# Twelve key and value steps walked straight by ScalarE and VectorE, and the first attention scores one chunk later

## The chip, the cores and the metric

The kernel runs on one core of a Trainium2 chip. A core has five engines that run their own instruction lists and meet only at semaphores: TensorE (PE, matrix products), ScalarE (ACT), VectorE (DVE), GpSimd (POOL) and SyncE (SP, which here only starts transfers). The metric is the time of one execution on the device in microseconds, from launch to end. Lower is better.

## The reference, cut to what matters

One inference step of a decoder layer. The rows x (1024 prompt tokens and 64 sample tokens, 1024 features) are normed and multiplied by `w_in`; the first 2304 of its columns are queries, keys and values of 12 heads of 64. Queries attend to dilated windows of keys in three groups of four heads.

```python
xn = rmsnorm(x, norm_mix)
proj = xn @ w_in
q, k, v, cb, cc, ch, ga, gb = jnp.split(proj, [...], axis=-1)
att, kv_rows = dilated_attention(q, k, v, rel_bias, kv_bufs)   # per group: softmax(q k^T * SCALE + bias) v
...
return x, kv_rows, conv_state      # kv_rows: the new keys and values, token by token, are outputs too
```

So every key and every value is needed twice: with features on the partitions (for the scores) and token by token (for the weighted sums and for the outputs).

## The kernel before, in words

Products are made in three passes of a high and a low part (`xhi`, `xlo` of the rows; `wh`, `wl` of the weights), so that float32 accuracy is kept. The projection goes by steps of 128 columns of `w_in`. Steps 0 to 5 are queries, 6 to 11 keys, 12 to 17 values; steps 6 to 17 are the twelve key and value steps, numbered `kv` = 0 to 11. The 1088 tokens of a step are three chunks `c` (352, 368 and 368 tokens), each in its own PSUM bank 0 to 2, each of 8 x 3 = 24 matmuls (`chunk`, lines 764 to 766).

For each step:

- SP loads the weights into `wr` (two buffers); ACT makes the high part `wh` (`split_hi`, line 1312) and DVE the low part `wl` (`split_lo`, line 1842). PE's first chunk of a step waits for `wl`.
- ACT copies chunks 0 and 2 out of PSUM into `stg` (lines 1427, 1431, 1432), DVE chunk 1 (line 1940), and ACT starts the store of `stg` to `d_T` (line 1436).
- The step's `stg` is then turned by PE into token order: nine transposes in three groups (`turn`, line 831), four into bank 3, four into bank 4, one into bank 5. DVE copies banks 3 and 5 (lines 1925, 1927) and ACT bank 4 (line 1390) into `tm`, and ACT starts four or five stores of `tm` (lines 1398 to 1414: `token_major_store`).

PE has the twelve steps written out: each chunk of step `kv` is followed by one group of turns of step `kv - 1`. ACT and DVE have them as a hardware loop of two passes, `Fori(0, 2)`, of six steps. Inside a pass they take the turned copies of step `kv - 1` in step `kv`. The sixth step of a pass has no next step in the pass, so its copies and stores stand behind it, at the end of the pass (`token_major(i * 6 + 5, ...)`), ahead of everything of the next pass. In a pass the addresses and wait values of the pass number come from registers; the wait ahead of a step's first copy is `i * 18 + 3 * max(k - 1, 0)` turned groups, for the first step of the second pass 18, that is, all groups of the first six steps.

After the twelve steps PE goes on to `pair(0, 0, first=True)`: two heads of the first group with two more projection steps (`st0`, `st1`) beside them. There it makes chunk 0 of `st0`, then all three groups of turns of step 11, waits for their copies out of banks 3 to 5 (`tm_d` 24, `tm_a` 12), and writes the first scores into banks 3 and 4 (`scores(g, i, 0)`, line 885). `scores` is called four times; each call waits until DVE has taken the scores before it out of the banks (`s_d`; `bias_scores`, line 1971, which adds the bias and takes the row minimum). ACT then makes the exponentials (line 1466). In a pair ACT's order is: exponentials of scores 0, `split_hi` of `st1`, chunk 0 of `st0`, exponentials of scores 1; DVE's is: `bias_scores` 0, `split_lo` of `st1`, `bias_scores` 1, chunk 1 of `st0`, `bias_scores` 2.

Of the kernel before, what the change touches and what calls it, by code (L numbers as in the profile page):

```python
# [35 lines left out]
ds = bass.ds  # L36
# [3 lines left out]
KD = D // P  # L40
# [123 lines left out]
def above_zero(value):  # L164


    return not isinstance(value, int) or value > 0
# [12 lines left out]
def build(nc, x_p, x_s, ckv, state, w_in, w_att, w_conv, w_o, conv_w, conv_b, rel_bias, g_mix,  # L180
# [8 lines left out]
    xhi = at("xhi", [P, KD, TOK], RA, F32R)  # L189
    xlo = at("xlo", [P, KD, TOK], RA + 34816, F32R)  # L190
# [106 lines left out]
    d_T = scratch("d_T", [3, ATT_W, TOK])  # L297
# [11 lines left out]
    def sem(name):  # L309
        return es.enter_context(nc.semaphore(name))  # L310
# [16 lines left out]
    tm_pe, tm_a, tm_d = sem("token_major_turned"), sem("token_major_by_act"), sem("token_major_by_dve")  # L327
# [421 lines left out]
    def _(pe):  # L749
        def chunk(st_, nk, c, hi, lo, tile_wait=None, k0=0, k1=None):  # L750

            if k0 == 0:
                if c == 0:

                    pe.wait_ge(w_lo, st_.s + 1)

                if above_zero(st_.s):
                    pe.wait_ge(taken[c], st_.s)
            t0, n = CH[c]
            for k in range(k0, k1 or nk):  # L760
                if tile_wait:
                    tile_wait(k)
                a, b = hi[:, k, t0:t0 + n], lo[:, k, t0:t0 + n]
                pe.matmul(bank[c][:, 0:n], wh[st_.p][:, k, :], a, start=(k == 0), stop=False)  # L764
                pe.matmul(bank[c][:, 0:n], wh[st_.p][:, k, :], b, start=False, stop=False)  # L765
                last = pe.matmul(bank[c][:, 0:n], wl[st_.p][:, k, :], a, start=False, stop=(k == nk - 1))  # L766
            if k1 in (None, nk):
                last.then_inc(ready, 1)
# [153 lines left out]
        def turn_stats(g, i):  # L922
            pe.wait_ge(pt_a, i * 5 + (10 * g + 4))
            pe.transpose(bank[6][0:32, 0:P], st[:].rearrange("p h k -> p (h k)"), ident[:]).then_inc(pt_pe, 1)

        def pair(g, i, first=False):
            st0, st1 = (Step(S_PROMPT + 4 * g + p, (2, i)) for p in range(2))
            if first:
                chunk(st0, KD, 0, xhi, xlo)
                for c in range(3):  # L930
                    turn(11, 5, c)

                pe.wait_ge(tm_d, 24)
                pe.wait_ge(tm_a, 12)
                scores(g, i, 0)
                chunk(st0, KD, 1, xhi, xlo)
                scores(g, i, 1)
                chunk(st0, KD, 2, xhi, xlo)
            else:
                scores(g, i, 0)  # L940
                chunk(st0, KD, 0, xhi, xlo)
                scores(g, i, 1)
                chunk(st0, KD, 1, xhi, xlo)
            scores(g, i, 2)
            turn_probs(g, i, 0)
            if first:
                chunk(st1, KD, 0, xhi, xlo)
            else:
                chunk(st0, KD, 2, xhi, xlo)
            scores(g, i, 3)  # L950
            turn_probs(g, i, 1)
            chunk(st1, KD, 1 if first else 0, xhi, xlo)
            turn_probs(g, i, 2)
            values(g, i, 0)
            chunk(st1, KD, 2 if first else 1, xhi, xlo)
            turn_probs(g, i, 3)
            if not first:
                chunk(st1, KD, 2, xhi, xlo)
            values(g, i, 1)
            turn_stats(g, i)  # L960
# [308 lines left out]
        for j in range(KD):  # L1269
            if j in turned:  # L1270
                t = turned[j]
# [33 lines left out]
    def _(act):  # L1305
# [79 lines left out]
        def token_major(kv, i, k):  # L1385

            act.wait_ge(tm_pe, kv * 3 + 2)

            act.wait_ge(tm_st[k % 2], tm_before(k, i))
            act.activation(tm[k % 2][:, 4:8, :], bank[4][:].rearrange("p (i c) -> p i c", i=4), ACT.Copy).then_inc(tm_a, 1)  # L1390

        def token_major_store(kv, i, k):

            p, g, cols = k % 2, k // 2, slice((k % 2) * P, (k % 2) * P + P)
            act.wait_ge(tm_a, kv + 1)
            act.wait_ge(tm_d, kv * 2 + 2)
            own = d_tm[ds(i, 1), g, :, :, cols].rearrange("o i p c -> (o i) p c")
            act.dma_start(own[0:8].rearrange("i p c -> p i c"), tm[p][:, 0:8, :]).then_inc(tm_st[p], 16)
            act.dma_start(own[8, 0:SAMP, :], tm[p][0:SAMP, 8, :]).then_inc(tm_st[p], 16)

            def part(out):
                return out.rearrange("l b n k h e -> (l b n) k (h e)")[:, ds(i, 1), cols].rearrange("n k c -> n (k c)")

            act.dma_start(part(kvs[g]), tm[p][0:SAMP, 8, :]).then_inc(tm_st[p], 16)
            out = part(kvp[g])
            if g == 0:
                act.dma_start(out, tm[p][:, 7, :]).then_inc(tm_st[p], 16)
            elif g == 1:

                act.dma_start(out.rearrange("(a r) c -> a r c", r=4), tm[p][:, 1:8:2, :]).then_inc(tm_st[p], 16)  # L1410
            else:

                for q in range(2):
                    act.dma_start(out.rearrange("(m i q) c -> q m i c", i=8, q=2)[q],
                                  tm[p][64 * q:64 * q + 64, 0:8, :]).then_inc(tm_st[p], 16)

        def qkv_step(st_, d_part, k, kv, i):

            p, g = k % 2, k // 2
            split_hi(st_ + 1, KD)  # L1420

            if above_zero(st_.before * 16):
                act.wait_ge(stg_st[p], st_.before * 16)
            if kv is not None:
                act.wait_ge(tm_pe, i * 18 + 3 * max(k - 1, 0))
            chunk_in(st_, 0)
            act.activation(*stage_chunk(p, g, 0), ACT.Copy).then_inc(taken[0], 1)
            if kv is not None and k:
                token_major(kv - 1, i, k - 1)
            chunk_in(st_, 2)  # L1430
            act.activation(*stage_chunk(p, g, 2), ACT.Copy).then_inc(stg_a, 1)
            act.activation(stg[p][:, SEQ:TOK], bank[2][:, SEQ - CH[2][0]:CH[2][1]], ACT.Copy).then_inc(taken[2], 1)
            act.wait_ge(stg_a, st_.s + 1)
            for c in range(3):
                act.wait_ge(taken[c], st_.s + 1)
            act.dma_start(d_part[k * P:(k + 1) * P, :], stg[p][:]).then_inc(stg_st[p], 16)
            if kv is not None and k:
                token_major_store(kv - 1, i, k - 1)

        act.wait_ge(ready, 5)  # L1440
        split_hi(Step(2), KD)
# [7 lines left out]
        act.dma_start(d_bt.rearrange("h g w -> h (g w)"), btab[:]).then_inc(bt_st, 16)  # L1449
        for k in range(3, 6):  # L1450
            qkv_step(Step(k), d_T[0], k, None, 0)
        with act.Fori(0, 2) as i:
            for k in range(6):
                qkv_step(Step(6 + k, (6, i)), d_T[ds(i + 1, 1)].rearrange("o f t -> (o f) t"), k, i * 6 + k, i)
            token_major(i * 6 + 5, i, 5)
            token_major_store(i * 6 + 5, i, 5)


        def exps(g, i, j):
# [37 lines left out]
        for g in range(NG):  # L1497
# [6 lines left out]
            with act.Fori(0, 2) as i:  # L1504
                st0, st1 = (Step(S_PROMPT + 4 * g + p, (2, i)) for p in range(2))
                f = i * 2
# [329 lines left out]
    def _(dve):  # L1836
# [83 lines left out]
        def token_major(kv, i, k, grp):  # L1920
            dve.wait_ge(tm_pe, kv * 3 + (grp + 1))

            dve.wait_ge(tm_st[k % 2], tm_before(k, i))
            if grp == 0:
                dve.tensor_copy(tm[k % 2][:, 0:4, :], bank[3][:].rearrange("p (i c) -> p i c", i=4)).then_inc(tm_d, 1)
            else:
                dve.tensor_copy(tm[k % 2][0:SAMP, 8, :], bank[5][0:SAMP, 0:P]).then_inc(tm_d, 1)

        def qkv_step(st_, k, kv, i):
            p, g = k % 2, k // 2  # L1930
            split_lo(st_ + 1, KD)
            if kv is not None and k:
                token_major(kv - 1, i, k - 1, 0)

            if above_zero(st_.before * 16):
                dve.wait_ge(stg_st[p], st_.before * 16)
            if kv is not None:
                dve.wait_ge(tm_pe, i * 18 + 3 * max(k - 1, 0))
            chunk_in(st_, 1)
            dve.tensor_copy(*stage_chunk(p, g, 1)).then_inc(taken[1], 1)  # L1940
            if kv is not None and k:
                token_major(kv - 1, i, k - 1, 2)

        for k in (2, 3):
            qkv_step(Step(k), k, None, 0)
# [2 lines left out]
        dve.tensor_copy(g2c[:], bank[6][:, 80:88]).then_inc(const_d, 1)  # L1948
        for k in (4, 5):
            qkv_step(Step(k), k, None, 0)  # L1950
        with dve.Fori(0, 2) as i:
            for k in range(6):
                qkv_step(Step(6 + k, (6, i)), k, i * 6 + k, i)
            token_major(i * 6 + 5, i, 5, 0)
            token_major(i * 6 + 5, i, 5, 2)


        def bias_scores(g, i, j):
# [58 lines left out]
        for g in range(NG):  # L2017
# [10 lines left out]
            with dve.Fori(0, 2) as i:  # L2028
                st0, st1 = (Step(S_PROMPT + 4 * g + p, (2, i)) for p in range(2))
                f = i * 2  # L2030
# [592 lines left out]
```

## Time and profile before

| | us |
|---|---|
| median of 3 runs (lowest, highest) | 1650.33 (1646.99, 1653.42) |
| the profiled execution's own time | 1651.21 |
| its span, first to last instruction | 1649.4 |
| PE busy in the span | 1609.4 (98%) |
| DVE busy, ACT busy | 858.1, 568.8 |
| mean granted TensorE clock | 0.995 of full speed |

The profile records one execution. The span is split over the engines' lists, and an idle stretch of an engine is named by what ended it. PE is busy nearly all the time, so what can move the end is where PE stands still or where its clock is granted at half speed. Matmuls overlap, so busy PE time is no sum of separate costs; the distance between the starts of the same piece of work in two steps is the better measure.

### The profile page before, as it was taken

The numbers are of one execution on the slowest core, as the hardware profiler recorded it, in microseconds if no ns is written. First come the engines' busy times: TensorE is split into PE (matmuls) and PEld (weight loads), VectorE is DVE, ScalarE is ACT, GpSimd is POOL, SyncE is SP. The second block draws the span as 40 slices with busy tenths as digits, with TensorE's granted clock in tenths as the row PEclk, the third lists the DMA queues.
The fourth block names the chain that finished last, engine by engine and source line by source line (L and its number), as shares of the span: only waits on it lengthen the run. The fifth ranks groups of instructions, "written<-read, shape, count | busy, mean of one in ns | idle before, by whom it ended". The sixth has DMA issues, their size and how long they took to land.

```text
span 1649.4 us, 30030 instructions
## 1 busy us (share of the span) xinstructions
PE 1609.4 (98%) x11087; PEld 1556.1 (94%) x11087; DVE 858.1 (52%) x1560; ACT 568.8 (34%) x1057; POOL 77.0 (5%) x101
## 2 busy tenths in 40 slices
PE   8999899999999999999999999999999999999997
PEld 7899898898988999999999999999999999999997
DVE  6112122333645444433656866666666665656686
ACT  5212123433534443211334514333241515152342
POOL 0160000000000000000023000000000000000012
PEclk9999999999999999999999999999999999999999
DMA  5444554322347877542222354453626172635512
GB/s 166 117 138 132 154 164 141 107 93 89 117 111 189 188 181 196 149 129 87 66 91 88 98 176 135 147 163 112 199 85 222 57 233 72 204 103 175 186 42 109
DMA packets 248351, 223.16 MB, mean 135 GB/s; under 512 B 26926, under 2 KB 222342, under 8 KB 248282
## 3 DMA queue, kind: packets, MB, share of 16 engines
q1 hardware_dynamic: 218574, 186.66, 38.2%
q10 hardware_dynamic: 26268, 28.31, 5.1%
q0 software_dynamic: 3440, 7.26, 1.5%
q8 instruction: 45, 0.74, 0.2%
q14 instruction: 24, 0.20, 0.0%
HBM read 153.46 MB, written 71.08 MB: 136 GB/s over the span
## 4 chain that ended last, share of the span: by engine, by line
PE 88%; DVE 4%; issue 2%; ACT 2%; DMA 1%; SPq 1%; ACTq 1%; DVEq 0%; POOL 0%; POOLq 0%
PE bank L764 14%; PE bank L765 13%; PE bank L766 13%; PE bank L1212 7%; PE bank L1213 7%; PE bank L1214 7%; PE bank L1132 6%; PE bank L1131 6%; PE bank L1130 6%; PE bank L885 1%; PE bank L918 1%; PE bank L987 1%; PE bank L904 1%; PE bank L831 1%; PE bank L1037 1%
## 5 line engine op out<-in xcount | busy, mean ns | idle before, releaser
L764 PE MATMUL bank<-xhi,wh 128*128 128x352 f32 (+1 forms) x1104 | 374.0, 339 | 10.5 <-DVE wl L1842 7.4
L765 PE MATMUL bank<-xlo,wh 128*128 128x352 f32 (+1 forms) x1104 | 362.2, 328 | 0.0
L766 PE MATMUL bank<-xhi,wl 128*128 128x352 f32 (+1 forms) x1104 | 361.6, 328 | 0.0
L764 PEld LDWEIGHTS bank<-xhi,wh 128*128 128x128 f32 x1104 | 208.7, 189 | 22.5 <-DVE wl L1842 8.0
L1212 PE MATMUL bank<-fhi,uh 128*128 128x368 f32 (+1 forms) x672 | 219.9, 327 | 0.4 <-DVE flo L2291 0.4
L1213 PE MATMUL bank<-flo,uh 128*128 128x368 f32 (+1 forms) x672 | 220.0, 327 | 0.0
L1214 PE MATMUL bank<-fhi,ul 128*128 128x368 f32 (+1 forms) x672 | 218.9, 326 | 0.0
L765 PEld LDWEIGHTS bank<-xlo,wh 128*128 128x128 f32 x1104 | 208.9, 189 | 0.0
L766 PEld LDWEIGHTS bank<-xhi,wl 128*128 128x128 f32 x1104 | 208.9, 189 | 0.0
L1658 ACT ACTIVATE uh<-uraw 128x512 fp32r<-128x512 f32 x135 | 85.0, 629 | 338.8 <-PE bank L1214 242.2
L1842 DVE TENSOR_TENSOR wl<-wr,wh 128x1024 fp32r<-128x1024 f32 x70 | 86.2, 1232 | 170.2 <-ACT wh L1312 170.2
L1132 PE MATMUL bank<-tall,ul 128*128 128x272 f32 x480 | 138.7, 289 | 0.0
L1131 PE MATMUL bank<-tall,uh 128*128 128x272 f32 x480 | 138.4, 288 | 0.0
L1130 PE MATMUL bank<-tall,uh 128*128 128x272 f32 x480 | 137.6, 287 | 0.5 <-DVE ul L2253 0.5
L2364 DVE TENSOR_TENSOR acc<-bank,r2b 128x352 f32<-128x352 f32 (+1 forms) x168 | 90.0, 536 | 85.3 <-PE bank L1214 82.4
L1212 PEld LDWEIGHTS bank<-fhi,uh 128*128 128x128 f32 x672 | 126.1, 188 | 1.6 <-DVE flo L2291 0.6
L1214 PEld LDWEIGHTS bank<-fhi,ul 128*128 128x128 f32 x672 | 126.5, 188 | 0.0
L1213 PEld LDWEIGHTS bank<-flo,uh 128*128 128x128 f32 x672 | 126.2, 188 | 0.0
L1130 PE MATMUL bank<-hall,uh 128*128 128x272 f32 x424 | 122.0, 288 | 1.7 <-DVE ul L2253 1.7
L1132 PE MATMUL bank<-hall,ul 128*128 128x272 f32 x424 | 122.4, 289 | 0.0
L1131 PE MATMUL bank<-hall,uh 128*128 128x272 f32 x424 | 122.2, 288 | 0.0
L1312 ACT ACTIVATE wh<-wr 128x1024 fp32r<-128x1024 f32 x70 | 68.5, 979 | 114.8 <-PE bank L766 61.3
(267 smaller groups left out, 2786.8 us busy)
## 6 DMA issues: line engine op xcount, KB each, us to landing
uraw<-in_w_ff_dram SPq DMA_DIRECT2D x128, 256.0 KB, 3.5
xring<-d_x SPq DMA_DIRECT2D x60, 544.0 KB, 4.5
d_x<-xring SPq DMA_DIRECT2D x56, 544.0 KB, 3.1
wr<-in_w_in_dram SPq DMA_DIRECT2D x46, 512.0 KB, 4.3
d_T<-stg ACTq DMA_DIRECT2D x18, 544.0 KB, 3.0
kvc<-in_cache_kv_g_dram SPq DMA_DIRECT2D x16, 512.0 KB, 6.0
kvc<-in_cache_kv_g_dram SPq DMA_DIRECT2D x32, 256.0 KB, 7.6
d_tm<-tm ACTq DMA_DIRECT2D x12, 512.0 KB, 3.7
```

What stands on the lines that cost most here:

```text
L764: pe.matmul(bank[c][:, 0:n], wh[st_.p][:, k, :], a, start=(k == 0), stop=False)
L765: pe.matmul(bank[c][:, 0:n], wh[st_.p][:, k, :], b, start=False, stop=False)
L766: last = pe.matmul(bank[c][:, 0:n], wl[st_.p][:, k, :], a, start=False, stop=(k == nk - 1))
L1130: pe.matmul(out, uh[p][:, k, :], a, start=start, stop=False, skip_group_check=True)
L1131: pe.matmul(out, uh[p][:, k, :], b, start=False, stop=False, skip_group_check=True)
L1132: return pe.matmul(out, ul[p][:, k, :], a, start=False, stop=stop, skip_group_check=True)
L1212: pe.matmul(out, uh[p][:, k, :], a, start=(k == 0), stop=False)
L1213: pe.matmul(out, uh[p][:, k, :], b, start=False, stop=False)
L1214: last = pe.matmul(out, ul[p][:, k, :], a, start=False, stop=(k == KF - 1))
L1658: act.activation(uh[(l - 3) % 2][:], src[:], ACT.Copy).then_inc(u_hi, 1)
L1842: dve.tensor_tensor(wl[st_.p][:, 0:nk, :], wr[st_.p][:, 0:nk, :], f32(wh[st_.p][:, 0:nk, :]), ALU.subtract).then_inc(w_lo, 1)
L2364: dve.tensor_tensor(acc[:, 0:n], bank[used[j % 2][c]][:, 0:n], r2b[:, t0:t0 + n], ALU.mult).then_inc(y_t, 1)
```

## The change

ACT and DVE get the twelve steps written out, `for kv in range(12)`, as PE has them. The turned copies of step 5, which stood at the end of the first pass, now stand inside step 6 as those of any other step do, and the wait ahead of a step's first copy is `3 * (kv - 1)` groups for every `kv` over 1 (15 instead of 18 for step 6). The copies and stores of step 11 stay behind the last step. Addresses and wait values are constants. Second, in the first pair PE makes chunk 1 of `st0` between the turns of step 11 and the first scores, and chunk 2 between scores 0 and 1; scores 1 and 2 then follow one another.

```diff
@@ PE: pair(g, i, first) @@
                 chunk(st0, KD, 0, xhi, xlo)
                 for c in range(3):
                     turn(11, 5, c)
-
+                chunk(st0, KD, 1, xhi, xlo)
                 pe.wait_ge(tm_d, 24)
                 pe.wait_ge(tm_a, 12)
                 scores(g, i, 0)
-                chunk(st0, KD, 1, xhi, xlo)
+                chunk(st0, KD, 2, xhi, xlo)
                 scores(g, i, 1)
-                chunk(st0, KD, 2, xhi, xlo)
@@ ACT: qkv_step @@
-            if kv is not None:
-                act.wait_ge(tm_pe, i * 18 + 3 * max(k - 1, 0))
+            if kv is not None and kv > 1:
+                act.wait_ge(tm_pe, 3 * (kv - 1))
             chunk_in(st_, 0)
             act.activation(*stage_chunk(p, g, 0), ACT.Copy).then_inc(taken[0], 1)
-            if kv is not None and k:
-                token_major(kv - 1, i, k - 1)
+            if kv:
+                token_major(kv - 1, (kv - 1) // 6, (kv - 1) % 6)
...
-            if kv is not None and k:
-                token_major_store(kv - 1, i, k - 1)
+            if kv:
+                token_major_store(kv - 1, (kv - 1) // 6, (kv - 1) % 6)
@@ ACT: the walk @@
-        with act.Fori(0, 2) as i:
-            for k in range(6):
-                qkv_step(Step(6 + k, (6, i)), d_T[ds(i + 1, 1)].rearrange("o f t -> (o f) t"), k, i * 6 + k, i)
-            token_major(i * 6 + 5, i, 5)
-            token_major_store(i * 6 + 5, i, 5)
+        for kv in range(12):
+            qkv_step(Step(6 + kv), d_T[kv // 6 + 1], kv % 6, kv, kv // 6)
+        token_major(11, 1, 5)
+        token_major_store(11, 1, 5)
@@ DVE: qkv_step and the walk, the same @@
...
-            if kv is not None:
-                dve.wait_ge(tm_pe, i * 18 + 3 * max(k - 1, 0))
+            if kv is not None and kv > 1:
+                dve.wait_ge(tm_pe, 3 * (kv - 1))
...
-        with dve.Fori(0, 2) as i:
-            for k in range(6):
-                qkv_step(Step(6 + k, (6, i)), k, i * 6 + k, i)
-            token_major(i * 6 + 5, i, 5, 0)
-            token_major(i * 6 + 5, i, 5, 2)
+        for kv in range(12):
+            qkv_step(Step(6 + kv), kv % 6, kv, kv // 6)
+        token_major(11, 1, 5, 0)
+        token_major(11, 1, 5, 2)
```

How ACT's list changes at the end of the first six steps. Before, at the end of a pass (the rows behind the stores of `kv` = 4 in `tm_117`; `tm_118` is the copy of the sixth step; L1452 is the branch back):

```order
L1414 DMA out_dram<-tm_117 512x1x128
L1387 ISA
L1390 ACTIVATE tm_118<-bank 128x512 [waits token_major_stored1,token_major_turned]
L1396 ISA [waits token_major_by_act]
L1398 ISA [waits token_major_by_dve]
L1398 DMA d_tm<-tm_118 128x8x128
L1399 ISA
L1399 DMA d_tm<-tm_118 64x128
L1404 DMA out_dram<-tm_118 64x128
L1452 REGISTER_ALU
L1452 COMPARE_AND_BRANCH
```

Of the change, the same place (L1311 is the high part of the next step's weights, L1426 the first copy of step 6, L1389 the turned copy of step 5):

```order
L1413 DMA out_dram<-tm_117 512x1x128 x2
L1311 ACTIVATE wh_64<-wr_62 128x1024 [waits chunk_ready,weights_in1]
L1426 ACTIVATE stg_115<-bank 128x352 [waits chunk_ready,token_major_turned,stage_stored0]
L1389 ACTIVATE tm_118<-bank 128x512 [waits token_major_stored1,token_major_turned]
L1430 ACTIVATE stg_115<-bank 128x304 [waits chunk_ready]
L1431 ACTIVATE stg_115<-bank 128x64
L1435 DMA d_T<-stg_115 128x1088 [waits chunk1_taken,chunk2_taken,chunk0_taken,stage_prompt_tail]
L1397 DMA d_tm<-tm_118 128x8x128 [waits token_major_by_dve,token_major_by_act]
```

The high part of the weights of step 7 and the first copy of step 6 have moved ahead of the turned copy of step 5; the register instructions are gone.

PE's list after the turns of step 11, where only the rows with a wait are shown (L831 is the last turn, L885 the scores, L764 the first matmul of a chunk, whose other 23 follow it, L904 the first turn of the probabilities). Before:

```order
L831 MATMUL bank<-ident,stg_116 64x128 [waits token_major_by_dve,tables_in]
L885 MATMUL bank<-kT,qT 128x128 [waits pair_in,scores_biased,token_major_by_act,token_major_by_dve]
L764 MATMUL bank<-xhi,wh_63 128x368 [waits chunk1_taken]
L885 MATMUL bank<-kT,qT 128x256 [waits scores_biased]
L764 MATMUL bank<-xhi,wh_63 128x368 [waits chunk2_taken]
L885 MATMUL bank<-kT,qT 128x256 [waits scores_biased]
L904 MATMUL bank<-ident,pS 128x128 [waits probs_by_act,scores_exp]
```

Of the change, the same rows:

```order
L831 MATMUL bank<-ident,stg_116 64x128 [waits token_major_by_dve,tables_in]
L764 MATMUL bank<-xhi,wh_63 128x368 [waits chunk1_taken]
L885 MATMUL bank<-kT,qT 128x128 [waits pair_in,scores_biased,token_major_by_act,token_major_by_dve]
L764 MATMUL bank<-xhi,wh_63 128x368 [waits chunk2_taken]
L885 MATMUL bank<-kT,qT 128x256 [waits scores_biased]
L885 MATMUL bank<-kT,qT 128x256 [waits scores_biased]
L904 MATMUL bank<-ident,pS 128x128 [waits probs_by_act,scores_exp]
```

Each chunk has moved one place ahead of its scores; from the third scores (the last L885 row) on the two lists are the same.

## Rows read from the trace of the kernel before

**Rows 1.** The page's part 1: busy us (share of span) x instructions.
```profile
PE 1609.4 (98%) x11087; PEld 1556.1 (94%) x11087; DVE 858.1 (52%) x1560; ACT 568.8 (34%) x1057; POOL 77.0 (5%) x101
```

**Rows 2.** Waits of PE, whole span: who waited, for whom: us, times, longest.
```profile
PE bank L764 <- DVE wl L1842: 7.4, 2, 6.5
...
PE bank L764 <- DVE xlo L1880: 2.0, 1, 2.0
...
PE bank L885 <- DVE tm L1927: 1.3, 1, 1.3
...
PE bank L885 <- DVE st L1971: 1.2, 1, 1.2
```

**Rows 3.** Timeline of ACT, 115 to 215: start, us, instruction [idle before <-releaser].
```profile
183.44 1.27 ACTq L1414 DMA_DIRECT2D out_dram<-tm  x2
...
194.52 1.28 ACTq L1414 DMA_DIRECT2D out_dram<-tm  x2
196.41 1.06 ACT L1312 ACTIVATE wh<-wr 128x1024 fp32r<-128x1024 f32 x1 [7.63 <-issue]
```

**Rows 4.** Timeline of DVE: low part of weights, ordinary step and second pass.
```profile
173.02 1.23 DVE L1842 TENSOR_TENSOR wl<-wr,wh 128x1024 fp32r<-128x1024 f32 x1 [6.08 <-ACT wh L1312]
...
197.50 1.23 DVE L1842 TENSOR_TENSOR wl<-wr,wh 128x1024 fp32r<-128x1024 f32 x1 [4.92 <-ACT wh L1312]
```

**Rows 5.** Timeline of PE, between step 6 and step 7.
```profile
191.99 0.27 PE L831 MATMUL bank<-ident,stg 128*64 128x128 f32 x1
198.78 0.66 PE L764 MATMUL bank<-xhi,wh 128*128 128x352 f32 x1 [6.52 <-DVE wl L1842]
...
205.17 0.60 PE L831 MATMUL bank<-ident,stg 128*128 128x128 f32 x4
```

**Rows 6.** Windows: stretch, length, busy us per engine, PEclk, DMA share, GB/s.
```profile
179.21:192.01 12.80, 12.80 (x83) 12.68 (x81) 0.98 (x2) 1.36 (x3) 0.00 (x0) 1.00 0.43 132
192.01:214.22 22.21, 15.69 (x83) 15.34 (x82) 4.42 (x6) 3.96 (x7) 0.00 (x0) 0.85 0.41 122
...
199.00:204.00 5.00, 5.00 (x18) 5.00 (x19) 1.40 (x2) 1.06 (x1) 0.00 (x0) 0.50 0.70 220
```

**Rows 7.** Timeline of PE from the turns of step 11 to scores 2.
```profile
269.46 1.14 PE L831 MATMUL bank<-ident,stg 128*128 128x128 f32 x9
...
271.91 0.93 PE L885 MATMUL bank<-kT,qT 64*128 64x128 f32 x8 [1.31 <-DVE tm L1927]
...
277.12 1.13 PE L885 MATMUL bank<-kT,qT 64*128 64x256 f32 x8
283.68 1.13 PE L885 MATMUL bank<-kT,qT 64*128 64x256 f32 x8 [1.22 <-DVE st L1971]
```

**Rows 8.** Chain that ended last, 262 to 290: start, us, what.
```profile
266.72 0.34 ACTq L1436
...
267.39 0.39 ACTq L1398
...
271.22 0.61 ACT tm L1390
...
274.81 1.75 ACTq L1414
...
280.04 0.96 ACT wh L1312
...
282.16 0.42 DVE pS L1971
```

**Rows 9.** Timeline of ACT in step 5, which has constant addresses.
```profile
103.83 0.26 ACT L1432 ACTIVATE stg<-bank 128x64 f32<-128x64 f32 x1
104.20 0.34 ACTq L1436 DMA_DIRECT2D d_T<-stg  x1
```

**Rows 10.** Windows behind two waits of PE (columns as in rows 6).
```profile
20.00:22.00 2.00, 2.00 (x9) 2.00 (x8) 1.28 (x6) 1.76 (x5) 0.00 (x0) 0.50 0.94 233
...
282.00:284.00 2.00, 0.78 (x5) 0.46 (x5) 2.00 (x10) 1.37 (x5) 0.00 (x0) 1.00 0.37 95
```

More of the change, by code:

```diff
@@ L1931, in qkv_step @@
             split_lo(st_ + 1, KD)
-            if kv is not None and k:
-                token_major(kv - 1, i, k - 1, 0)
+            if kv:
+                token_major(kv - 1, (kv - 1) // 6, (kv - 1) % 6, 0)
             if above_zero(st_.before * 16):
                 dve.wait_ge(stg_st[p], st_.before * 16)
-            if kv is not None:
-                dve.wait_ge(tm_pe, i * 18 + 3 * max(k - 1, 0))
+            if kv is not None and kv > 1:
+                dve.wait_ge(tm_pe, 3 * (kv - 1))
             chunk_in(st_, 1)
             dve.tensor_copy(*stage_chunk(p, g, 1)).then_inc(taken[1], 1)
-            if kv is not None and k:
-                token_major(kv - 1, i, k - 1, 2)
+            if kv:
+                token_major(kv - 1, (kv - 1) // 6, (kv - 1) % 6, 2)
         for k in (2, 3):
```

## The prediction

> **What bounds the kernel now.** I read the page's busy times first: PE is busy 98% of the span [rows 1], so only the places where PE stands still or runs slowly can give much. The list of PE's waits comes next: the longest by far is a first matmul that waited 6.5 us for the low part of weights, and two shorter ones, 1.3 and 1.2 us, stand at the scores [rows 2]. All three lie where the change works, so I went to the timelines there.
>
> The first is between steps 6 and 7. PE ends the last turn of step 5 at 192.26 (191.99 + 0.27) and starts step 7 at 198.78 [rows 5]. It waits for `wl` of step 7, which DVE starts at 197.50 [rows 4], which waits for `wh`, which ACT starts at 196.41 [rows 3]. ACT is that late because at the end of the first pass it must first copy and store the turned step 5, which PE turns only during step 6: the last of these stores is issued at 194.52 + 1.28 = 195.80 [rows 3], and the branch follows. In an ordinary step DVE starts `wl` at 173.02 [rows 4], while PE needs it at about 179.21, where its next step starts [rows 6].
>
> The second is the step from the turns of step 11 to the third scores. PE ends the turns at 270.60, waits 1.31 us for the turned copies, and waits 1.22 us again ahead of scores 2 at 283.68 [rows 7]. The chain of waits shows what lies behind the second: not PE, but ACT from 266.72 on. Its stores of step 10, its copy at 271.22, its stores of step 11 until 276.56 (274.81 + 1.75), the exponentials of scores 0, the high part of `st1`'s weights at 280.04; then DVE's low part and from 282.16 its `bias_scores` 1, whose last result frees scores 2 [rows 8].
>
> **The change part by part.**
>
> *The end of the first pass.* In the straight walk ACT's `wh` of step 7 and its first copy of step 6 come ahead of the turned copy of step 5, as in every other step, and the first copy needs only the turns of step 4. So step 6 becomes an ordinary step. An ordinary step takes PE 12.80 us from the start of its first chunk to that of the next; the one from 192.01 takes 22.21 [rows 6]. The difference, 22.21 - 12.80 = 9.41 us, is the gain. It has two parts: the wait of 6.52 us [rows 5], and a stretch behind it in which the granted clock is 0.50, that is 1.2 instead of 2.4 GHz. That stretch lasts 5.00 us or a little more [rows 6] and so loses about 2.5 us; the remaining 0.4 is the first matmul (0.66 us) and a clock that rises inside a matmul. Is something else late there next? The turned copies and five stores of step 5 now run in step 6 behind chunk 2, as those of step 4 do in step 5; those end at 183.44 + 1.27 = 184.71 [rows 3], and 2.3 us for `wh` and `wl` behind them would end at 187.0, against 192.01: 5 us of room. I take 9.4; the nearest bounds are 6.5 (only the wait goes) and 9.6 (some of the room in the following step too).
>
> *Register instructions.* In the loop every store is led by register instructions. From the end of one store's issue (266.72 + 0.34) to the start of the next (267.39) pass 0.33 us [rows 8]; in step 5, with constant addresses, the copy that ends at 104.09 is followed by its store 0.11 us later [rows 9]. In ordinary steps ACT has the 5 us of room, so this gives nothing there. It gives something where ACT is the bound, from 266.72 to 276.56: some dozen gaps of 0.1 to 0.33 us, some 2 us in all if they went altogether, some 1.2 if 0.1 us of each stays. Against that, ACT's copy of step 11 cannot come before PE's second group of turns, and the last issue took 1.75 us, which I read as a queue that was full and that empties no sooner for being filled sooner. I take 0.6, with 0 and 1.2 as ends; a loss of 0.5 (issues that become longer because they come closer together) is the end below.
>
> *The scores one chunk later.* PE no longer waits 1.31 us at 270.60: it makes chunk 1 first. Its work up to scores 2 is scores 0 and chunk 1 (271.91 to 277.12, 5.21 us) and scores 1 and chunk 2 (277.12 to 282.46, where the wait of 1.22 begins: 5.34 us) [rows 7]. In the new order it would be through at 270.60 + 10.55 = 281.15. But scores 2 must wait for `bias_scores` 1, which stands behind DVE's `wl` of `st1`, behind ACT's `wh`, behind the exponentials and the stores. That chain does not get shorter by the order on PE: chunk 1 takes 277.12 - 272.84 = 4.28 us [rows 7], so scores 0 now run from about 274.9 to 275.8, and with 0.42 us for one `bias_scores` instruction [rows 8] the first result is there at about 276.3, before ACT is through its stores (276.56). So scores 2 stay at 283.68, less what the register instructions give; the waits of 1.31 and 1.22 become one of 2.53, or 1.9 after the 0.6. I cost the reorder itself at 0. Its ends are 0 and 1.9 (all of the wait that is left goes too). Queued behind the waiting scores on PE are the turns of probabilities and chunk 0 of `st1`, which wait for the same chain anyway. SP's and POOL's lists are not touched; the wait at 271.91 was ended by the copies and not by a transfer, so queries and keys are there.
>
> **Sum.** 9.4 + 0.6 + 0 = 10.0 us. Against the profiled execution's own time, 1651.21 (its span of 1649.4 and 1.81 around it), that gives 1641.2; the median of the runs is 0.88 lower, 1650.33, which gives 1640.3. What follows waits for PE or its own engines, so I pass the gain to the end whole.
>
> **A rule that speaks against it.** Behind the wait of 6.5 us the clock fell to 0.50 [rows 6]; behind one of 2.0 us early in the kernel too [rows 2, 10]; behind the 1.2 us ahead of scores 2 it stayed at 1.00 [rows 10]. The new wait of 1.9 to 2.5 us lies between them. The Trainium skill, "TensorE: Matmul & The Clock Gate", Part 1 on the clock gate, says that the clock depends on how busy TensorE was of late and that there are only the two rates; by it one longer wait can cost what two short ones did not. Whether this one does, no row here decides.
>
> **Rivals.**
>
> - *The clock falls behind the new wait.* Price as in rows 6: 5 us at half, 2.5 us. Gain 7.5, 1642.8. For it: 2.0 us was enough once. Against it: here PE works without pause before and after it, and 1.2 us did nothing.
> - *Scores 2 come earlier too*, because ACT's stores shrink by more than I allow or the exponentials come first: gain 9.4 + 2.5 = 11.9, 1638.4. Against it: the full queue.
> - *The stall at step 7 goes only in part*: the stores of steps 4 and 5 come closer to those transfers that step 7 and 8 need, and a wait of some 4 us stays, perhaps without a fall of the clock: gain about 5, 1645.3. Against it: all other steps carry the same load with no wait.
> - *Slower.* Straight lists of twelve steps make ACT or DVE late in every step, for instance in getting their instructions. It decides from 5 us per step on, the room computed above; at 7 us each of the eleven turned steps would cost 2 us, 22 in all, so 1650.3 - 10.0 + 22 = 1662. For it only that a loop's body is short; against it: steps 2 to 5 stand straight already, and their store follows in 0.11 us [rows 9].
>
> **How the numbers follow.** Forecast (gain 9 to 11) 0.62, clock 0.17, earlier scores 0.10, part of the stall 0.08, slower 0.03. The three runs of before differ by 6.4 us, so a median carries about 2 us; half a per cent, 8.25 us, is about what a measurement tells from no change, and my forecast lies only 1.7 beyond it. So I give it 0.78 to be over that line, the clock rival 0.3, the earlier scores 0.95: 0.48 + 0.05 + 0.10 = 0.63 for faster; 0.03 slower; 0.34 same. The range: 1635.8 (the earlier scores less the noise) to 1645.5 (the clock rival and the stall in part).
>
> **What would show it.** The first matmul of step 7 follows the last turn of step 5 without a gap, `wh` of step 7 starts some 7 us before PE needs it, and the granted clock stays at 1.00 there; the distance of steps 6 and 7 is 12.8 us. No wait at the first scores; one of about 2 us ahead of scores 2, ended by DVE, with ACT's stores still in the chain. The sum is wrong if a wait for `wl` is left at any step, if the clock falls behind scores 1, or if the wait at scores 2 is under 1 us.

## The result and the profile after

The changed kernel takes 1639.12 us (median of 4 runs, 1637.33 to 1642.80); the kernel before takes 1650.26 beside it. The ratio is 0.9936, with a 95% interval of 0.9909 to 0.9962: 11.1 us faster by the medians, 10.6 by the ratio, 10.0 forecast. The profiled execution's own time is 1642.80 (span 1641.0), 8.4 less than the 1651.21 of before. It is also the slowest of the four runs, and the one with the lowest mean granted clock (0.995; the runs of 1640.20, 1638.03 and 1637.33 have 0.998, 0.999 and 0.999). Its profile shows a loss to the clock in the tail (below).

The page's part 1 of the changed kernel, in the form of [rows 1]:

```profile
span 1641.0 us, 29804 instructions
PE 1609.3 (98%) x11087; PEld 1556.7 (95%) x11087; DVE 858.3 (52%) x1560; ACT 569.0 (35%) x1057; POOL 76.9 (5%) x101
```

The same work on every engine. Only the instructions that are not counted as busy became fewer (30030 before). The gain can only be time in which PE stood still or ran slowly. The list of PE's waits says which:

```profile
PE bank L885 <- DVE st L1968: 1.7, 1, 1.7
...
PE bank L764 <- DVE wl L1840: 0.9, 1, 0.9
```

Against [rows 2], the wait of 6.5 us for `wl` is gone (the 0.9 that is left lies elsewhere, it was the second of the two in 7.4), the 1.3 at scores 0 is gone, and the 1.2 ahead of scores 2 is now 1.7.

PE at the boundary of steps 6 and 7, and the two steps beside it as windows (columns as in [rows 6]):

```profile
192.51 0.27 PE L831 MATMUL bank<-ident,stg 128*64 128x128 f32 x1
192.53 0.41 PE L764 MATMUL bank<-xhi,wh 128*128 128x352 f32 x1
```

```profile
179.72:192.53 12.81, 12.81 (x83) 12.71 (x82) 2.65 (x4) 2.77 (x5) 0.00 (x0) 1.00 0.57 173
192.53:205.33 12.80, 12.80 (x83) 12.70 (x82) 2.65 (x4) 2.55 (x5) 0.00 (x0) 1.00 0.56 172
```

Step 7 starts right behind the turn, both steps are ordinary ones, and the clock stays at 1.00, where [rows 5] had the wait of 6.52 and [rows 6] a stretch of 22.21 us with a clock of 0.85. What made it possible stands in the timeline of ACT, with the stores of step 4, the high part of step 7's weights and then the copy of step 6:

```profile
183.76 1.31 ACTq L1413 DMA_DIRECT2D out_dram<-tm  x2
185.17 1.06 ACT L1311 ACTIVATE wh<-wr 128x1024 fp32r<-128x1024 f32 x1 [4.50 <-issue]
186.13 0.45 ACT L1426 ACTIVATE stg<-bank 128x352 f32<-128x352 f32 x1
```

`wh` of step 7 starts at 185.17, 7.4 us before PE needs it, instead of 196.41 [rows 3]. DVE's `wl` follows at 186.26 instead of 197.50 [rows 4].

PE from the turns of step 11 on (line, operation, and in brackets the wait):

```profile
260.49 1.14 PE L831 MATMUL bank<-ident,stg 128*128 128x128 f32 x9
...
265.54 0.93 PE L885 MATMUL bank<-kT,qT 64*128 64x128 f32 x8
...
270.60 1.14 PE L885 MATMUL bank<-kT,qT 64*128 64x256 f32 x8
273.42 1.13 PE L885 MATMUL bank<-kT,qT 64*128 64x256 f32 x8 [1.68 <-DVE st L1968]
```

The first of these turns comes 8.97 us earlier than in [rows 7]. Step 6 began 0.51 later in this execution (179.72 against 179.21, [rows 6]), so 9.48 us are gone between the start of step 6 and these turns: 9.40 in the two steps above (12.80 + 22.21 against 12.81 + 12.80) and 0.08 behind them. Scores 2 come 10.26 earlier: from the turns to them it is 12.93 us, 14.22 before, 1.29 less.

From there the lead holds and grows by about 1 us (a wait of 0.75 us in the gate stage of before, which the profile puts down to issue, is absent in this execution; it is there again, 0.69, in another execution of the same kernel). In the tail some of it is lost. The windows of the changed kernel there:

```profile
1605.00:1610.00 5.00, 5.00 (x24) 5.00 (x24) 2.47 (x6) 0.72 (x2) 0.00 (x0) 0.50 0.01 3
1610.00:1615.00 5.00, 5.00 (x23) 5.00 (x24) 1.36 (x5) 0.57 (x2) 0.86 (x1) 0.51 0.00 0
```

and the worst one of before:

```profile
1620.00:1625.00 5.00, 5.00 (x29) 4.96 (x28) 2.33 (x7) 0.48 (x3) 0.87 (x1) 0.66 0.00 0
```

Behind a stretch in which PE is busy for only 3.12 of 5 us (1600 to 1605) the clock stands at half for 10 us here, which loses up to 5 us; in the execution of before the one window at 0.66 loses 1.7. The difference of up to 3.3 is about what the lead loses there: it is 11.32 us at a matmul ahead of the tail (1567.90 against 1579.22) and 8.4 at the end. It does not go with the change: over 1590 to 1630 the mean clock was 0.96 before, 0.87 after, and in the seven profiles below 1.00, 1.00, 0.87, 0.87, 0.96, 1.00 and 0.96. So one profiled execution carries 2 to 3 us of this, and the medians are the better measure of the sum. They have an open end of their own: over whole executions the mean granted clock is 0.994 in the middle of 19 further runs of before and 0.998 in the middle of the ten runs of the changed kernel, while the boundary accounts for only 0.002 of that (0.15 of 22.21 us in 1650). The other 0.002, an estimate of at most 3 us, is not traced to a place.

### The profile page after: what moved, and what is told of

It reads as the page before. It is cut to its first block, busy times and chain, and to the rows that moved or that the text cites. A ratio compares the mean times of both kernels' runs of the same rounds, so it can differ in the third digit from the quotient of the medians.

```text
span 1641.0 us, 29804 instructions
## 1 busy us (share of the span) xinstructions
PE 1609.3 (98%) x11087; PEld 1556.7 (95%) x11087; DVE 858.3 (52%) x1560; ACT 569.0 (35%) x1057; POOL 76.9 (5%) x101
## 4 chain that ended last, share of the span: by engine, by line
PE 90%; DVE 3%; ACT 2%; issue 2%; SPq 1%; DMA 1%; ACTq 0%; DVEq 0%; POOL 0%; POOLq 0%
PE bank L764 14%; PE bank L765 13%; PE bank L766 13%; PE bank L1211 7%; PE bank L1212 7%; PE bank L1213 7%; PE bank L1131 6%; PE bank L1130 6%; PE bank L1129 6%; PE bank L885 1%; PE bank L918 1%; PE bank L986 1%; PE bank L831 1%; PE bank L904 1%; PE bank L1036 1%
## 5 line engine op out<-in xcount | busy, mean ns | idle before, releaser
L764 PE MATMUL bank<-xhi,wh 128*128 128x352 f32 (+1 forms) x1104 | 372.3, 337 | 4.0 <-DVE xlo L1878 2.0
L764 PEld LDWEIGHTS bank<-xhi,wh 128*128 128x128 f32 x1104 | 207.6, 188 | 15.2 <-issue 7.2
L1311 ACT ACTIVATE wh<-wr 128x1024 fp32r<-128x1024 f32 x70 | 68.6, 979 | 109.8 <-PE bank L766 72.6
```

## The experiments

Seven kernels. The first, second and fourth divide the change; the third writes the loops out and leaves copies and order as they were; the last three try the wait at scores 2. All distances below are from the profile of each, the first turn of step 11 to scores 2 being the measure for the second place.

**The straight walk alone** (`e1_straight_old_scores`): the changed kernel with the old order of the first pair.

```diff
                 for c in range(3):
                     turn(11, 5, c)
-                chunk(st0, KD, 1, xhi, xlo)
                 pe.wait_ge(tm_d, 24)
                 pe.wait_ge(tm_a, 12)
                 scores(g, i, 0)
-                chunk(st0, KD, 2, xhi, xlo)
+                chunk(st0, KD, 1, xhi, xlo)
                 scores(g, i, 1)
+                chunk(st0, KD, 2, xhi, xlo)
```

> The straight walk with the first pair's chunks and scores in the order of before. Theory (the whole gain comes from the turned copies of step 5 moving into step 6 and from ACT's shorter stores; the order of the scores is worth nothing): the distance of steps 6 and 7 is 12.8 us; PE waits about 1.0 us for the turned copies of step 11 and at most 0.3 us at scores 2; scores 2 start 12.6 to 12.9 us after the first turn of step 11 (changed kernel: 12.93); time within 1 us of the changed kernel, about 1639. Rival (the reorder takes the two waits of 1.3 and 1.2 us away, the walk only the stall): scores 2 start 14.2 us after the first turn of step 11, as before, and the time is 1.3 us longer than that of the changed kernel.

Measured: 1637.50 (4 runs), ratio 0.9928 (0.9908 to 0.9948). PE in its profile:

```profile
179.22 0.27 PE L831 MATMUL bank<-ident,stg 128*64 128x128 f32 x1
...
192.03 0.27 PE L831 MATMUL bank<-ident,stg 128*64 128x128 f32 x1
...
260.01 1.14 PE L831 MATMUL bank<-ident,stg 128*128 128x128 f32 x9
262.22 0.93 PE L885 MATMUL bank<-kT,qT 64*128 64x128 f32 x8 [1.06 <-DVE tm L1926]
267.25 1.14 PE L885 MATMUL bank<-kT,qT 64*128 64x256 f32 x8
272.54 1.13 PE L885 MATMUL bank<-kT,qT 64*128 64x256 f32 x8
```

The boundary is whole (12.81 us a step) and the wait ahead of scores 2 is gone without the reorder: 12.53 us from the turns, 0.40 less than in the changed kernel. The straight walk carries the whole gain. (It misses two of its expectations by little: 12.53 is just under 12.6, and the time is 1.6 us under that of the changed kernel and not within 1, with intervals that overlap.)

**The reorder alone** (`e2_scores_only`): the kernel before with the new order of the first pair.

```diff
-
+                chunk(st0, KD, 1, xhi, xlo)
                 pe.wait_ge(tm_d, 24)
                 pe.wait_ge(tm_a, 12)
                 scores(g, i, 0)
-                chunk(st0, KD, 1, xhi, xlo)
-                scores(g, i, 1)
                 chunk(st0, KD, 2, xhi, xlo)
+                scores(g, i, 1)
```

> Only the first pair's order is changed; ACT and DVE keep the loop of two passes. Theory: scores 2 hang on ACT's stores and start 14.2 us after the first turn of step 11, as before (14.22); the two waits of 1.31 and 1.22 us become one of about 2.5 us ahead of scores 2; the stall of 6.5 us at step 7 stays; time as before, 1650. Rival (the reorder gives the waits back): scores 2 12 to 13 us after the turn, 1.3 to 2.5 us faster than before. If the clock falls behind the wait of 2.5 us, a stretch at 0.50 follows it and about 2.5 us are lost.

Measured: 1651.32 (10 runs), ratio 1.0003 (0.9993 to 1.0013).

```profile
198.13 0.66 PE L764 MATMUL bank<-xhi,wh 128*128 128x352 f32 x1 [6.52 <-DVE wl L1841]
...
268.02 1.14 PE L831 MATMUL bank<-ident,stg 128*128 128x128 f32 x9
...
281.79 1.13 PE L885 MATMUL bank<-kT,qT 64*128 64x256 f32 x8 [2.52 <-DVE st L1970]
```

The stall of 6.52 stays. The waits of 1.31 and 1.22 [rows 7] become one of 2.52, as the prediction had it (2.53, without its 0.6 for the register instructions; that the two agree so closely is partly luck, see below). The 0.45 us by which 13.77 is shorter than 14.22 is ACT's last two stores, 2.05 us instead of 2.47. The reorder is worth nothing, to within 2 us.

**The loops written out, the copies where they were** (`e3_written_out_copies_at_pass_end`): the kernel before with constants in place of the registers.

```diff
-        with act.Fori(0, 2) as i:
+        for i in range(2):
             for k in range(6):
-                qkv_step(Step(6 + k, (6, i)), d_T[ds(i + 1, 1)].rearrange("o f t -> (o f) t"), k, i * 6 + k, i)
+                qkv_step(Step(6 + i * 6 + k), d_T[i + 1], k, i * 6 + k, i)
             token_major(i * 6 + 5, i, 5)
             token_major_store(i * 6 + 5, i, 5)
...
-        with dve.Fori(0, 2) as i:
+        for i in range(2):
...
```

> The kernel before with its two passes written out with constants, but the turned copies of step 5 still at the end of the first pass and the wait for 18 groups still there; scores in the order of before. Theory: the stall at step 7 stays at 5.3 to 6.0 us instead of 6.52 (only register instructions and the branch, some 1 us, go), the clock falls to 0.50 behind it again, the distance of steps 6 and 7 is 20.5 to 21.7 us instead of 22.21; scores 2 start 12.6 to 13.0 us after the first turn of step 11 instead of 14.22, for ACT's stores are shorter; time about 2.3 us under before, 1648. Rival (the constants are the gain, the place of the copies does not matter): stall under 2 us, time about 1640.

Measured: 1649.20 (10 runs), ratio 0.9982 (0.9971 to 0.9993), that is 3.0 us faster by the ratio (1.2 to 4.8) and 2.2 by the medians. PE and the window behind the wait:

```profile
192.71 0.27 PE L831 MATMUL bank<-ident,stg 128*64 128x128 f32 x1
198.89 0.66 PE L764 MATMUL bank<-xhi,wh 128*128 128x352 f32 x1 [5.91 <-DVE wl L1842]
...
204.27 0.60 PE L831 MATMUL bank<-ident,stg 128*128 128x128 f32 x4
```

```profile
200.00:202.00 2.00, 2.00 (x9) 2.00 (x8) 1.01 (x1) 0.96 (x1) 0.00 (x0) 0.50 0.59 148
```

The wait is 0.61 shorter and no more, and the clock falls behind it again. The stretch from this turn to that of the next step is 20.59 us, against 22.21 in [rows 6] and 21.51 in the second experiment, so it differs by 0.7 among executions with the loop too. With the 1.67 that scores 2 come earlier behind the turns of step 11 (12.55 instead of 14.22, [rows 7]) the profile's 3.3 is near the 3.0 of the runs; but 1.16 of the 1.67 is a short last pair of stores in this execution (1.31 instead of 2.47), which does not come from the constants (below). So the loop as such isn't the cost of the boundary: what is left of it is the place of the turned copies and the number in the wait, which the next experiment takes apart.

**The same place, a later wait** (`e4_moved_copies_wait_18`): the changed kernel, but the first copy of step 6 waits for all the turns of step 5 again.

```diff
             if kv is not None and kv > 1:
-                act.wait_ge(tm_pe, 3 * (kv - 1))
+                act.wait_ge(tm_pe, 18 if kv == 6 else 3 * (kv - 1))
```

(and the same on DVE)

> The changed kernel with the wait of before, 18 turned groups instead of 15, ahead of the first copies of step 6 on ACT and DVE; the copies of step 5 stay inside step 6. Theory: ACT and DVE take chunks 0 and 1 of step 6 only behind its last turn, about 0.1 us after it, and the first takes 0.45 us, so PE's first chunk of step 7 waits 0.8 to 1.0 us for its bank and the distance of steps 6 and 7 is 13.6 to 13.9 us; the high part of step 7's weights is long there; the clock stays at 1.00; time about 1 us above the changed kernel, 1640. Rival (the wait for 18 groups makes most of the stall): a wait of 4 us or more at step 7, then the clock falls and the time is 1645 or more.

Measured: 1639.97 (4 runs), ratio 0.9926 (0.9909 to 0.9943).

```profile
192.20 0.27 PE L831 MATMUL bank<-ident,stg 128*64 128x128 f32 x1
193.16 0.40 PE L764 MATMUL bank<-xhi,wh 128*128 128x352 f32 x1 [0.69 <-ACT stg L1426]
...
206.13 0.27 PE L831 MATMUL bank<-ident,stg 128*64 128x128 f32 x1
...
274.98 1.13 PE L885 MATMUL bank<-kT,qT 64*128 64x256 f32 x8 [2.36 <-DVE st L1968]
...
282.27 1.13 PE L885 MATMUL bank<-kT,qT 64*128 64x256 f32 x8
```

```profile
276.00:278.00 2.00, 2.00 (x11) 1.96 (x10) 0.41 (x3) 0.49 (x1) 0.00 (x0) 0.58 0.40 119
```

The wait itself is 0.69 us (0.8 to 1.0 expected), but from turn to turn the step takes 13.93 us, where the first experiment has 12.81: step 7 starts 0.96 us behind the turn instead of 0.02, and its second chunk takes 0.17 longer. So the number in the wait is worth 1.1 us, with the clock at 1.00 behind it; the other 8.3 of the 9.4 is the place of the copies, with the 0.61 of the register instructions in it. At scores 2 the profile shows something else: behind a wait of 2.36 the clock fell, and scores 3 come 7.29 us after scores 2. In the changed kernel it is 5.71 (273.42 to 279.13). This execution, 1645.74, was the slowest of its four (1636.89, 1638.60 and 1641.35 the others), with 0.87 in the tail as well.

**Half a chunk between the scores** (`e5_chunk_in_halves`): the changed kernel with chunk 2 cut in two around scores 1, and DVE's `bias_scores` 1 ahead of the weights, in both pairs of the first group.

```diff
                 scores(g, i, 0)
-                chunk(st0, KD, 2, xhi, xlo)
+                chunk(st0, KD, 2, xhi, xlo, None, 0, KD // 2)
                 scores(g, i, 1)
+                chunk(st0, KD, 2, xhi, xlo, None, KD // 2, KD)
...
+                if g == 0:
+                    bias_scores(g, i, 1)
                 split_lo(st1, KD)
                 prompt_chunk(g, st0, f, 0)
-                if g < 2:
+                if g == 1:
                     bias_scores(g, i, 1)
```

> The changed kernel with chunk 2 of the first pair's st0 made in two halves, scores 1 between them, and in the first group VectorE's bias_scores 1 ahead of its low part of st1's weights. Theory (scores 2 in the changed kernel hang on scores 1 and its bias_scores, and on the low part ahead of that): no wait at scores 0, none over 0.3 us at scores 2; scores 2 start 11.5 to 11.9 us after the first turn of step 11 (changed kernel 12.93, straight walk with old scores 12.53); no new wait for wl at chunk 0 of st1; time 1.0 to 1.4 us under the changed kernel. Rival (scores 2 hang on ScalarE's stores and exponentials whatever the order): 12.5 to 12.9 us, time as the changed kernel.

Measured: 1637.31 (6 runs), ratio 0.9925 (0.9909 to 0.9941).

```profile
259.48 1.14 PE L831 MATMUL bank<-ident,stg 128*128 128x128 f32 x9
...
270.85 1.14 PE L885 MATMUL bank<-kT,qT 64*128 64x256 f32 x8
```

No wait is left, 11.37 us (11.5 to 11.9 expected) instead of 12.93, although ACT's last two stores took 2.52 us here. So the wait at scores 2 can be taken out by an order in which `bias_scores` 1 depends on neither the weights nor ACT. By the runs it is 1.5 us faster than the changed kernel beside it (1638.82, below); the two intervals overlap, so this shows in the trace and isn't shown in the time. In the second pair the order gives nothing: from scores 0 to scores 2 it is 10.13 us there and 10.12 in the changed kernel beside it.

**A longer wait** (`e6_longer_wait_at_scores`) and **the changed kernel again** (`e7_changed_kernel_again`), on the same chip as the fifth. The first adds three copies on ACT into a tile that is still unused, 2.61 us, ahead of the exponentials; it leaves nothing out.

```diff
...
         token_major(11, 1, 5)
         token_major_store(11, 1, 5)
+        for n in range(3):
+            act.wait_ge(root_warm, n + 1)
+            act.activation(cO[:].rearrange("p a g c -> p (a g c)"), f32_of(xhi[:, 0, 0:768]), ACT.Copy).then_inc(root_warm, 1)
```

> The changed kernel with three added ScalarE copies of 768 columns, each behind the one before, between the stores of step 11 and the exponentials; they take about 0.8 us each and write a tile that is overwritten later. Theory: scores 2 come 2.0 to 2.4 us later and PE's wait ahead of them is 3.7 to 4.1 us instead of 1.68; behind it the granted clock falls to 0.50 for 4 to 5 us, so scores 3 come 7.5 to 8.3 us after scores 2 instead of 5.71; time 4 to 5 us above the changed kernel. Rival (the clock falls only behind waits like the one of 6.5 us): scores 3 5.7 us after scores 2, time 2.2 us above the changed kernel.

> The changed kernel once more, to be compared with the two others of this call on the same chip. Theory: steps 6 and 7 12.8 us apart, scores 2 12.6 to 12.9 us after the first turn of step 11, where the last two stores of step 11 take 1.3 us to issue, 13.6 to 14.0 where they take 2.0 to 2.5; a wait of 1.4 to 2.5 us ahead of scores 2, with or without a fall of the clock; time 1639.

Measured: 1643.81 (6 runs, ratio 0.9957, 0.9942 to 0.9972) and 1638.82 (6 runs, ratio 0.9932, 0.9917 to 0.9948). The wait and the clock behind it, with the longer wait:

```profile
276.10 1.50 PE L885 MATMUL bank<-kT,qT 64*128 64x256 f32 x8 [4.43 <-DVE st L1973]
...
283.39 1.14 PE L885 MATMUL bank<-kT,qT 64*128 64x256 f32 x8
```

```profile
278.00:280.00 2.00, 2.00 (x10) 2.00 (x9) 0.70 (x5) 0.72 (x2) 0.00 (x0) 0.50 0.00 0
```

and in the changed kernel again:

```profile
272.71 1.13 PE L885 MATMUL bank<-kT,qT 64*128 64x256 f32 x8 [1.95 <-DVE st L1968]
...
278.42 1.13 PE L885 MATMUL bank<-kT,qT 64*128 64x256 f32 x8
```

```profile
275.00:277.00 2.00, 2.00 (x14) 2.00 (x14) 1.82 (x9) 1.65 (x7) 0.00 (x0) 1.00 0.02 4
```

2.5 us of additional wait (4.43 against 1.95) cost 5.0 us of time: the wait itself, 1.6 us for the clock (7.29 instead of 5.71 to scores 3), and 0.9, which is within the spread of the runs. The wait is longer than the 3.7 to 4.1 expected, since the last pair of stores took 1.97 here, and the fall of the clock costs less (7.29, not 7.5 to 8.3). The wait at scores 2 is on the path that sets the end, and the rival of the clock is a real mechanism. It did not act here in either profile of the changed kernel. In the second of these, scores 2 come 13.19 us after the first turn, where 13.6 to 14.0 was expected for a last pair of 2.0 to 2.5 us (it takes 1.98): a pair that is 0.62 longer than in the first profile moves `wh` by 0.60 (9.46 against 8.86) and scores 2 only by 0.26.

## Why the prediction was right

*The end of the first pass* (9.4): 9.48 measured. Each link of the argument is in the trace: `wh` 7.4 us ahead of its need, no wait, the clock at 1.00, a step of 12.81. The third experiment shows that writing out the loop alone does not do it, the first that the reorder isn't needed for it, and the fourth puts the wait's number at 1.1. That no other wait took its place was right as well: step 6 with its copies (2.77 us of busy ACT, 1.36 before) stays inside the room of 5 us, since ACT's stores of step 5 run from 193.35 to 197.63 and PE needs the next weights at 205.33.

*Register instructions and stores* (0.6, with 0 to 1.2): the place is right, the reasoning about its parts was only half so. ACT's `wh` of `st1` can be followed back to the first turn of step 11: it starts 10.49 us behind it before, and 8.86 after. The rows of ACT in the changed kernel:

```profile
257.61 0.34 ACTq L1435 DMA_DIRECT2D d_T<-stg  x1
...
258.47 1.08 ACTq L1398 DMA_DIRECT2D d_tm<-tm  x1
...
264.73 1.36 ACTq L1413 DMA_DIRECT2D out_dram<-tm  x2
266.29 1.28 ACT L1464 ACT_TABLE_LOAD   x1 [3.68 <-issue]
...
269.35 1.05 ACT L1311 ACTIVATE wh<-wr 128x1024 fp32r<-128x1024 f32 x1
```

and of before, three that [rows 8] does not show so (the chain there begins a row where ACT becomes the bound):

```profile
267.94 0.73 ACTq L1399 DMA_DIRECT2D d_tm<-tm  x1
...
274.09 2.47 ACTq L1414 DMA_DIRECT2D out_dram<-tm  x2
276.88 1.28 ACT L1466 ACT_TABLE_LOAD   x1 [5.07 <-issue]
```

The gaps shrink, from 0.33, 0.16 and 0.10 us ahead of the second to fourth store to 0.10, 0.03 and 0.04, but the store that took 0.73 now takes 1.08: this is the loss that the prediction named as its end below. From the first store to the start of the last pair the issues sum to 5.35 us before and 6.10 after, so that three quarters of the 1.0 us of gaps that went came back in them. The whole stretch is 7.37 us before (266.72 to 274.09) and 7.12 after, 7.10 to 7.13 in the first, third, fourth, fifth and seventh experiments: 0.25. A shorter way to the first store (0.14) and out of the last loop (0.12) come to it. So the constants give 0.5, against the 0.6 forecast. The prediction's own sum of the gaps was loose: from 266.72 to 276.56 there are eleven of them, those inside the pairs included, 1.7 us in all and not some 2, and with 0.1 us of each left 0.6 would go and not 1.2.

The rest of the 1.63 is the last pair of stores, 2.47 before and 1.36 after, and this term was missing. It is not the constants either: the pair takes 1.3 in the first and third experiments, 2.05 in the second, which keeps the loops, and 2.38, 2.52, 1.97 and 1.98 in the fourth to seventh, which have constants. The prediction read a queue that was full and took it as fixed; it comes and goes with the execution. With 0.5 for the constants and the pair's own difference, `wh` in the changed kernel again should come 0.5 + 0.49 earlier than before, counted from the turns; it comes 1.03 earlier. One of its two stores takes 0.55 to 0.70 us in every profile; the other does so too in three of the nine and takes 1.32 to 1.84 in six, sometimes the first and sometimes the second. Why was not settled.

*The scores one chunk later* (0): right where ACT's chain is late. In the second experiment the reorder moves nothing, and in the seventh, `wh` and scores 2 come earlier by the same 1.03. Where the last pair is short it costs 0.3 to 0.4: in the changed kernel's profile `wh` came 1.63 earlier and scores 2 only 1.29. DVE's rows show why:

```profile
270.43 1.23 DVE L1840 TENSOR_TENSOR wl<-wr,wh 128x1024 fp32r<-128x1024 f32 x1 [2.59 <-ACT wh L1311]
271.89 0.43 DVE L1968 CUSTOM_DVE_ANT_0 pS<-bank,bU 128x256 f32<-128x256 f32 x1 [0.24 <-PE bank L885]
```

With the weights done, `bias_scores` 1 still waits 0.24 for PE's scores 1, which end at 271.74 because the reorder put a chunk ahead of them. In the old order they end at 268.39 (267.25 + 1.14), and the first experiment reaches scores 2 after 12.53 us. The prediction looked at the first result of scores 0 in the new order and not at that of scores 1. The wait of 1.9 that it forecast is 1.68 and 1.95, in part by luck. The prediction has PE through at 281.15, 11.69 us behind the first turn; it is 11.25 in the changed kernel and in the second experiment, because the pieces overlap at their joints (chunk 1 starts 0.90 us behind the first turn, at 261.39, and not after the 1.14 that the turns last). ACT's chain came earlier as well, by 0.69 and 0.43 against the forecast in the two profiles of the changed kernel and by 0.45 in the second experiment, so the distance between the two moved little.

*Passing the gain on whole*: right to within what the rows can tell. 10.26 at scores 2 becomes 11.3 at 1568 by the wait in the gate stage that comes and goes, and 8.4 at the end by the clock in the tail.

*The rivals*. The clock: not behind scores 1 in either profile of the changed kernel, but in the fourth and sixth experiments, at 1.6 us and not the 2.5 priced. The length of the wait alone does not decide it: 2.52 us left the clock at 1.00 in the second experiment, 2.36 let it fall in the fourth. The wait of 2.0 us early in the kernel, which the prediction counted for this rival (2.0 us was enough once), says the same more plainly. It is 1.99 us in all nine profiles, and the clock fell behind it in six and stayed at 1.00 in three (the second, fifth and seventh experiments). The changed kernel alone has both. The wait and the window from 22 to 24 us in its first profile:

```profile
19.98 0.43 PE L764 MATMUL bank<-xhi,wh 128*128 128x352 f32 x1 [1.99 <-DVE xlo L1878]
22.00:24.00 2.00, 1.85 (x7) 1.40 (x7) 2.00 (x2) 1.91 (x4) 0.00 (x0) 0.50 0.16 46
```

and in its second:

```profile
19.20 0.43 PE L764 MATMUL bank<-xhi,wh 128*128 128x352 f32 x1 [1.99 <-DVE xlo L1878]
22.00:24.00 2.00, 1.65 (x13) 1.65 (x14) 2.00 (x3) 1.91 (x6) 0.00 (x0) 1.00 0.32 88
```

With that the Trainium skill, "TensorE: Matmul & The Clock Gate", Part 1, by which the rate hangs on how busy TensorE was of late, is not contradicted, and these rows do not show what else goes into it. Earlier scores: 1.29 us, about half of the 2.5 that the rival took. The stall in part and slower: none of the twelve steps has a wait for its weights.

The forecast of the sum is closer than its parts deserve: the second place gave 1.29 and 1.03 in two profiles instead of 0.6, of which the constants account for 0.5 and the last pair of stores, which the prediction took as fixed, for the rest. 9.48 + 1.29 gives 10.8 against 10.0, and the medians say 11.1 (the ratio 10.6), with an interval that reaches from about 6 to 15 us (0.9962 and 0.9909 of 1650).

## What to carry to other kernels

When an engine's list ends a loop's pass with leftover work, look at what the next pass needs first from that engine: here 2.3 us of `wh` and `wl` stood behind work for which PE had only just started to supply the input, and moving them ahead was worth more than the wait itself, since PE came back at half clock. Writing out the loop alone gave only its register instructions, and three quarters of their gaps came back as longer issues of the stores. Before moving work on the engine that waits, follow the chain that it waits for: as long as this ends on another engine, a reorder only merges the waits, and an order that frees the chain (the fifth experiment) has to be changed on both.

## What the runs showed of the hardware

- The issue of a store on ACT was longer where the one before it had just ended: the second `d_tm` store of step 10 takes 1.08 us with a gap of 0.03 ahead of it and 0.73 with one of 0.16, that of step 11 0.74 and 0.61. Three quarters of what the gaps lost came back in the issues. The short gaps come with constant addresses in all profiles, so the two are not separated.
- The last pair of `out` stores took 1.31 to 2.52 us over nine profiles; neither constants nor the order on PE decides it, and the cause stays open.
- The granted clock stayed at 1.00 behind waits of 1.68, 1.95 and 2.52 us at the same place in the program, and fell behind 2.36 and 4.43 (0.58 and 0.56 over 4 us behind the first; 0.68, 0.50 and 0.96 over 6 us behind the second), which cost 1.6 us each time. Behind one and the same wait of 1.99 us early in the kernel it fell in six profiles and stayed in three.
- Runs of one kernel spread over 4 to 9 us (1637.33 to 1642.80 of the changed kernel), and the longer ones have the lower mean clock. In the profiles the mean clock of the tail, 1590 to 1630, differs from 0.87 to 1.00 and carries 2 to 3 us of it.
